# Depthwise convolution of a Conformer module: TensorE's taps first, VectorE's taps in place in their PSUM bank

## The chip, the cores and the metric

The kernel runs on one core of one Trainium2 chip. The metric is the device time of one execution in microseconds (us), the median of several runs. VectorE is DVE in the profile, ScalarE ACT, GpSimd POOL, TensorE PE (its weight loads PEld), SyncE SP.

## What is computed

One inference step of a two-layer decoder: a mixer layer with a mixture of experts, then a Conformer convolution layer with a second mixture of experts, for 512 prompt tokens and 8 samples of one token. The change touches the Conformer convolution alone:

```python
C_WIDTH, C_KERNEL = 1024, 31
def causal_dwconv(x_ext, w):
    return lax.conv_general_dilated(x_ext, w[:, None, :], window_strides=(1,), padding='VALID',
                                    dimension_numbers=('NWC', 'WIO', 'NWC'), feature_group_count=ch)
def conformer_conv(h, conv_buf, w_pw1, b_pw1, w_dw, b_dw, ln_g, ln_b, w_pw2, b_pw2, prompt):
    u = h @ w_pw1 + b_pw1
    a, gate = jnp.split(u, 2, axis=-1)
    u = a * jax.nn.sigmoid(gate)
    ext = jnp.pad(u, ((0, 0), (C_KERNEL - 1, 0), (0, 0)))
    y = causal_dwconv(ext, w_dw) + b_dw
    y = jax.nn.silu(layernorm(y, ln_g, ln_b))
    return y @ w_pw2 + b_pw2, ext[:, -(C_KERNEL - 1):]
```

So for each of 1024 channels, y[n] is a sum of 31 products of a tap weight with a shifted copy of u, and the bias.

## The kernel before, in words

The program is a chain of parts with a barrier of all engines between them: mixer, first experts (`moe_part(0)`), `conv_part` (L1665), second experts (`moe_part(1)`). Inside a part each engine works through its own list in the order written; semaphores (the dictionary `F`) are the only links.

In `conv_part` channels lie on partitions: 8 channel tiles of 128 (c = 0 to 7), each with 512 prompt tokens in the free dimension, all fp32. Per tile:

- **glu on TensorE** (L1756): for each of the halves a and gate, 8 matmuls of 8 columns (the samples, L1764) and 8 of 512 columns (L1767), into the banks 2·(c mod 2) and 2·(c mod 2)+1. From c = 2 on it waits for `u_made`, that VectorE has read those banks for tile c-2. The trace has two records for each fp32 matmul, so a whole glu is four timeline rows: x16 of L1764, x16 of L1767, and both again.
- **sigmoid on ScalarE** (L1877), then **glu on VectorE** (L1931): (a + bias) · sigmoid(gate) goes into `ext`, which has 30 zero columns ahead of the 512.
- **31 taps over three engines.** TensorE takes the last 4 (`taps`, L1770 to L1781): matmuls of a diagonal matrix with a shifted view of `ext`, into bank 5 + c mod 2. VectorE takes the first 20 (`pair_taps`, L1945): y = ext · weight + y, with y in SBUF; the first (L1955) also adds the bias. It goes through two tiles at a time, one instruction of each in turn, and each instruction waits until the last but one is complete. The middle 7 are made by ScalarE (`products`, L1863: one product for each tap, into 3 buffers `term`) and summed by GpSimd into `acc` (L1710, 6 additions a tile).
- **the sum** (`add_taps`, L1934): VectorE adds TensorE's bank to y (L1938, which frees the bank by `taps_used`) and GpSimd's `acc` (L1943, which frees `acc` by `acc_used`). It does so for the pair before, in the middle (j = 10) of the next pair's taps, and for the last pair at the end.

ScalarE's list is sigmoid(0), sigmoid(1), products(0), sigmoid(2), products(1), and so on: a sigmoid stands behind the products of two tiles back. TensorE's list is glu(0), glu(1), then glu(2p), glu(2p+1), taps(2p-2), taps(2p-1) for p = 1 to 3, then taps(6), taps(7).

Behind it the layer norm across channels needs all tiles: `mean(0)` (L1819) waits for `acc_used` of all 8; then norm, swish, the second projection (L1841) and the residual follow for 5 token tiles. SyncE prefetches expert weights into the ring buffer once the last glu has been made (`glu_done`, L1736).

Of the kernel before, what the change touches and what calls it, by code (L numbers as in the profile page):

```python
# [8 lines left out]
NP_, NS_ = 512, 8  # L9
# [73 lines left out]
def build(nc, A, O):  # L83
    f32, i32, u32 = mybir.dt.float32, mybir.dt.int32, mybir.dt.uint32
    ALU = mybir.AluOpType
# [3 lines left out]
    with ctx:  # L89
# [7 lines left out]
        def sem(name):  # L97

            handle = scope[0].enter_context(nc.semaphore(name))
            (lasting if scope[0] is ctx else part_sems).append(handle)  # L100
            return handle
# [33 lines left out]
        P = ctx.enter_context(nc.psum_tensor("psum", [128, 8, 512], f32))  # L135
# [24 lines left out]
        def rows(t):  # L160
            return NS_ if t == TT else 128
# [6 lines left out]
        dve_seq, act_seq, pool_seq = sem("dve_seq"), sem("act_seq"), sem("pool_seq")  # L168
# [1463 lines left out]
        CT = D // 128  # L1632
# [3 lines left out]
        C = {}  # L1636
# [28 lines left out]
        def conv_part():  # L1665
            part_begins()
            F = {n: sem("cv_" + n) for n in """vec_in st_in w1a_in w1b_in w2_in b2_in vec_turned vec_copied st_turned st_used pad_set
                 diag_made glu_done sig_made u_made us_arg us_sig us_made taps_done taps_used out_turned out_copied
                 mean_done centred squared var_done var_made rooted arg_made swish_sig z_made pw_done pw_added biased ys_made ys_summed term_made term_used acc_used""".split()}
            norm = Norm(2, A["norm_mix"][1], C["ht"], C["hn"], C["gain"], AR[:, 0:D], False, lambda e, t: None)  # L1670
            w1 = A["w_pw1"][0].rearrange("(k p) n -> p k n", p=128)
# [1 line left out]
            tap = lambda c, j: vec[:, c, j:j + 1]  # L1673
            bdw, lng, lnb, ba, bg = (vec[:, :, CK + i] for i in range(5))
# [3 lines left out]
            def cols(t):  # L1678
                return slice(t * 128, t * 128 + rows(t))

            with nc.Block() as block:
# [63 lines left out]
                def _(pe):  # L1745
# [10 lines left out]
                    def glu(c):  # L1756
                        if c % 4 == 0:
                            pe.wait_ge(F["w1b_in" if c else "w1a_in"], 32)
                        if c >= 2:
                            pe.wait_ge(F["u_made"], c - 1)  # L1760
                        for g in range(2):
                            for k in range(KT):
                                w = W1[:, k, g * D + c * 128:g * D + (c + 1) * 128]
                                nc.tensor.matmul(P[:, 4, g * 64 + c * NS_:g * 64 + (c + 1) * NS_], w, HT[:, k, NP_:TOK], start=(k == 0), stop=(k == KT - 1))  # L1764
                            for k in range(KT):
                                w = W1[:, k, g * D + c * 128:g * D + (c + 1) * 128]
                                last = nc.tensor.matmul(P[:, 2 * (c % 2) + g, :], w, HT[:, k, 0:NP_], start=(k == 0), stop=(k == KT - 1))  # L1767
                        last.then_inc(F["glu_done"], 1)

                    def taps(c):  # L1770
                        pe.wait_ge(F["u_made"], c + 1)
                        pe.wait_ge(F["diag_made"], c + 1)
                        if c == 0:
                            pe.wait_ge(F["st_used"], CT // 2)
                            pe.wait_ge(F["pad_set"], 1)
                        if c >= 2:
                            pe.wait_ge(F["taps_used"], c - 1)
                        for j in range(TAPS_PE):
                            at = CK - TAPS_PE + j
                            last = nc.tensor.matmul(P[:, 5 + c % 2, :], C["diag"][:, c, j, :], C["ext"][:, c, at:at + NP_], start=(j == 0), stop=(j == TAPS_PE - 1))  # L1780
                        last.then_inc(F["taps_done"], 1)  # L1781
# [11 lines left out]
                    glu(1)  # L1793
                    for p in range(1, CT // 2):
                        glu(2 * p)
                        glu(2 * p + 1)
                        taps(2 * p - 2)
                        taps(2 * p - 1)
                    taps(CT - 2)
                    taps(CT - 1)  # L1800

# [28 lines left out]
                    def project(t):  # L1830
                        r = rows(t)
                        pe.wait_ge(F["z_made"], t + 1)
                        for hf in range(2):
                            g = 2 * t + hf
                            if g == 0:
                                pe.wait_ge(F["w2_in"], 16)
                                pe.wait_ge(F["taps_used"], CT)
                            if g >= 4:
                                pe.wait_ge(F["pw_added"], g - 3)
                            for k in range(CT):  # L1840
                                last = nc.tensor.matmul(P[0:r, 4 + g % 4, :], C["y"][:, k, cols(t)], W2[:, k, hf * 512:(hf + 1) * 512], start=(k == 0), stop=(k == CT - 1))  # L1841
                            last.then_inc(F["pw_done"], 1)
# [4 lines left out]
                    for t in range(NT):  # L1847
                        if t + 2 < NT:
                            mean(t + 2)
                        if t + 1 < NT:  # L1850
                            variance(t + 1)
                        project(t)
# [54 lines left out]
                def _(dve):  # L1907
                    V = nc.vector
                    link = Chain(dve, dve_seq)
# [6 lines left out]
                    for i in range(CT // 2):  # L1916
                        dve.wait_ge(F["st_turned"], i + 1)
                        for c in (2 * i, 2 * i + 1):
                            src = P[:, 5 + i % 3, (c % 2) * 240:(c % 2) * 240 + 240].rearrange("p (b k) -> p b k", b=NS_)
# [7 lines left out]
                    def glu(c):  # L1927
                        if c == 0:
                            dve.wait_ge(n_turned, 3 * HALVES)
                        dve.wait_ge(F["sig_made"], c + 1)  # L1930
                        V.scalar_tensor_tensor(out=C["ext"][:, c, ROW0:ROW0 + NP_], in0=P[:, 2 * (c % 2), :], scalar=vec[:, c, CK + 3:CK + 4], in1=C["sig"][:, c % 2, 0:NP_],  # L1931
                                               op0=ALU.add, op1=ALU.mult).then_inc(F["u_made"], 1)

                    def add_taps(c):  # L1934
                        for x in (c, c + 1):
                            dve.wait_ge(F["taps_done"], x + 1)
                            y = C["y"][:, x, 0:NP_]
                            V.tensor_tensor(y, y, P[:, 5 + x % 2, :], ALU.add).then_inc(F["taps_used"], 1)  # L1938
                        for x in (c, c + 1):
                            y = C["y"][:, x, 0:NP_]  # L1940
                            dve.wait_ge(F["taps_used"], x + 1)
                            dve.wait_ge(F["term_used"], (x + 1) * TAPS_POOL)
                            V.tensor_tensor(y, y, C["acc"][:, x % 2, :], ALU.add).then_inc(F["acc_used"], 1)  # L1943

                    def pair_taps(c):  # L1945

                        dve.wait_ge(F["u_made"], c + 2)
                        for j in range(TAPS_DVE):
                            if c and j == 10:
                                dve.wait_ge(dve_seq, link.n)  # L1950
                                add_taps(c - 2)
                            for x in (c, c + 1):
                                y, src = C["y"][:, x, 0:NP_], C["ext"][:, x, j:j + NP_]
                                if j == 0:
                                    ins = V.tensor_scalar(y, src, tap(x, 0), bdw[:, x:x + 1], ALU.mult, ALU.add)  # L1955
                                else:
                                    ins = V.scalar_tensor_tensor(out=y, in0=src, scalar=tap(x, j), in1=y, op0=ALU.mult, op1=ALU.add)  # L1957
                                link.n += 1
                                ins.then_inc(dve_seq, 1)
                                dve.wait_ge(dve_seq, link.n - 1)  # L1960
                        dve.wait_ge(dve_seq, link.n)

                    glu(0)
                    glu(1)
                    dve.wait_ge(F["pad_set"], 1)
                    pair_taps(0)
                    for p in range(1, CT // 2):
                        glu(2 * p)
                        glu(2 * p + 1)
                        if p == CT // 2 - 1:  # L1970
# [12 lines left out]
                            link(V.tensor_tensor(ys, ys, gs, ALU.add))  # L1983
                            V.tensor_tensor(C["y"][:, :, NP_:TOK], ys, bc(bdw), ALU.add).then_inc(F["ys_made"], 1)
                        pair_taps(2 * p)
                    add_taps(CT - 2)
                    dve.wait_ge(F["acc_used"], CT)

                    def centre(t):
# [73 lines left out]

        moe_part(0)
        conv_part()
        moe_part(1, final=True)

# [33 lines left out]
```

## Time and profile before

| | us |
|---|---|
| runs of before: median (lowest to highest) | 1984.48 (1982.22 to 1987.23) |
| the profiled execution: its own time | 1981.05 |
| its span | 1979.3 |

In the page, TensorE is busy for 1491.3 us (75% of the span), VectorE for 561.0 (28%), ScalarE for 290.4 (15%), GpSimd for 299.7 (15%). These are shares over parts that have different limits: the two mixtures of experts stream weights by DMA, and `conv_part` does not. The timelines are read as start, duration, engine, line, operation, shapes, number of instructions merged, and in brackets the idle time before and what ended it.

### The profile page before, as it was taken

How to read it: one execution, taken by the hardware profiler on the slowest of the kernel's cores; microseconds unless marked ns; L12 is line 12 of the kernel's file. 1: busy time of each engine (PE TensorE's matmuls, PEld its weight loads, DVE VectorE, ACT ScalarE, POOL GpSimd, SP SyncE). 2: the span in 40 equal slices, each digit the busy share in tenths (PEclk: the TensorE clock that was granted, in tenths of full speed). 3: DMA queues.
4: the chain of work that ended last, by engine and by line, in shares of the span. 5: the costliest groups of instructions: out<-in, count | busy, mean ns of one | idle time of the engine just before them, and what ended most of it. 6: DMA issues, size and time to landing. Idle time of an engine off the chain costs nothing. (4 is left out here: it accounts for less than half of the span.)

```text
span 1979.3 us, 21880 instructions
## 1 busy us (share of the span) xinstructions
PE 1491.3 (75%) x8496; PEld 850.9 (43%) x8496; DVE 561.0 (28%) x1100; ACT 290.4 (15%) x569; POOL 299.7 (15%) x379
## 2 busy tenths in 40 slices
PE   6999447794599787777744999289479987777771
PEld 3553234452555444444423555154455544444440
DVE  1023644421511101001022599952331101010104
ACT  2122320102011000000002122231201100000001
POOL 1000010000012111111101464300011111111100
PEclk9999555787599999999985999689569999999995
DMA  7600000125589999999958000300639999999993
GB/s 202 225 24 0 6 2 2 23 22 197 244 354 419 419 420 421 420 421 420 420 225 288 39 0 22 152 0 0 222 145 419 419 421 421 420 420 420 420 394 154
DMA packets 96981, 478.09 MB, mean 242 GB/s; under 512 B 23416, under 2 KB 26504, under 8 KB 47737
## 3 DMA queue, kind: packets, MB, share of 16 engines
q1 hardware_dynamic: 82776, 448.40, 55.8%
q0 software_dynamic: 14144, 28.88, 5.1%
q8 instruction: 38, 0.62, 0.1%
q14 instruction: 23, 0.18, 0.0%
HBM read 467.49 MB, written 28.27 MB: 250 GB/s over the span
## 5 line engine op out<-in xcount | busy, mean ns | idle before, releaser
L1194 PE MATMUL psum<-ring,arena 128*64 128x256 f32 x4096 | 471.1, 384 | 93.5 <-DMA ring<-in_w_expert_up 55.2
L1194 PEld LDWEIGHTS psum<-ring,arena 128*64 128x64 f32 x4096 | 293.6, 138 | 253.4 <-DMA ring<-in_w_expert_up 76.1
L1215 PE MATMUL psum<-ring,arena 128*64 128x512 f32 x1024 | 238.9, 608 | 72.7 <-issue 71.0
L1215 PEld LDWEIGHTS psum<-ring,arena 128*64 128x64 f32 x1024 | 79.0, 139 | 187.8 <-issue 183.9
L1957 DVE SCALAR_TENSOR_TENSOR ring<-arena,ring 128x512 f32<-128x512 f32 x152 | 142.8, 1012 | 0.0
L1297 DVE COPY arena<-psum 128x512 f32<-128x512 f32 x64 | 44.3, 692 | 321.5 <-PE psum L1215 321.5
L1319 POOL COPY arena<-arena 128x1 int32 (+1 forms) x122 | 23.3, 191 | 731.9 <-DVE arena L1297 633.2
L1767 PE MATMUL psum<-arena,ring 128*128 128x512 f32 x256 | 116.5, 609 | 0.0
L1288 DVE TENSOR_TENSOR arena<-psum,arena 128x256 f32<-128x256 f32 x64 | 27.2, 425 | 298.0 <-ACT arena L1260 298.0
L1710 POOL TENSOR_TENSOR ring<-ring 128x512 f32<-128x512 f32 x48 | 86.4, 1802 | 80.6 <-DVE ring L1943 60.8
L1291 DVE TENSOR_TENSOR arena<-arena,psum 128x256 f32<-128x256 f32 x64 | 27.0, 421 | 235.7 <-PE psum L1194 235.7
L1254 ACT ACTIVATE arena<-psum 128x512 f32<-128x512 f32 x64 | 38.2, 597 | 361.1 <-PE psum L1181 361.1
L259 PE MATMUL psum<-keep,arena 128*128 128x128 f32 x128 | 27.1, 401 | 83.1 <-DVE arena L249 83.1
L459 PE MATMUL psum<-ring,arena 128*128 128x512 f32 (+3 forms) x240 | 80.0, 489 | 0.0
L1329 POOL DMA_INDIRECT arena<-h_rows,arena x64 | 66.9, 1046 | 55.0 <-POOL arena L1319 54.1
L622 PE MATMUL psum<-ring 128*128 128x512 f32 (+1 forms) x160 | 72.6, 609 | 0.0
L1767 PEld LDWEIGHTS psum<-arena,ring 128*128 128x128 f32 x256 | 48.4, 194 | 55.2 <-issue 55.2
L1841 PE MATMUL psum<-ring 128*128 128x512 f32 (+1 forms) x160 | 70.4, 598 | 0.0
L1264 ACT ACTIVATE arena<-psum 128x256 f32<-128x256 f32 x64 | 24.6, 384 | 301.6 <-PE psum L1203 301.6
L1326 POOL DMA_INDIRECT y_rows<-arena x58 | 59.5, 1026 | 51.2 <-POOL arena L1319 51.2
L448 PE MATMUL psum<-arena,ring 128*128 128x512 f32 x144 | 64.0, 598 | 0.3 <-ACT arena L234 0.3
L259 PEld LDWEIGHTS psum<-keep,arena 128*128 128x128 f32 x128 | 24.6, 215 | 87.3 <-DVE arena L249 87.0
(370 smaller groups left out, 1434.5 us busy)
## 6 DMA issues: line engine op xcount, KB each, us to landing
ring<-in_w_expert_gate SPq DMA_DIRECT2D x64, 2048.0 KB, 34.1
ring<-in_w_expert_up SPq DMA_DIRECT2D x64, 2048.0 KB, 34.3
ring<-in_w_expert_down SPq DMA_DIRECT2D x64, 2048.0 KB, 34.3
arena<-y_rows SPq DMA_DIRECT2D x16, 512.0 KB, 6.4
ring<-in_w_pw SPq DMA_DIRECT2D x4, 2048.0 KB, 20.9
ring<-in_w_in_mix SPq DMA_DIRECT2D x3, 2048.0 KB, 20.5
ring<-in_w_out_mix SPq DMA_DIRECT2D x1, 4096.0 KB, 28.8
h_rows<-arena POOLq DMA_DIRECT2D x8, 512.0 KB, 3.3
```

The lines of the kernel that those rows point to most:

```text
L259: last = nc.tensor.transpose(P[:, (2 * t + j) % 4, k * 128:(k + 1) * 128], self.HN[:, t % 2, (4 * j + k) * 128:(4 * j + k + 1) * 128], ident)
L448: last = nc.tensor.matmul(P[:, 4 + m % 2, :], WT[:, k, m * 128:(m + 1) * 128], HT[:, k, 0:NP_], start=(k == 0), stop=(k == KT - 1))
L459: last = nc.tensor.matmul(P[0:r, g % 4, 0:hi - lo], HT[:, k, t * 128:t * 128 + r], WN[:, k, lo:hi], start=(k == 0), stop=(k == KT - 1))
L622: last = nc.tensor.matmul(P[0:r, 4 + g % 4, :], M["mix"][:, k, t * 128:t * 128 + r], WO[:, k, hf * 512:(hf + 1) * 512], start=(k == 0), st ...
L1194: last = nc.tensor.matmul(P[q * CAP:(q + 1) * CAP, bank, 0:HF], Q["xt"][:, c, h, :], w[:, h, c, q * HF:(q + 1) * HF], start=(h == 0 and c ...
L1215: last = nc.tensor.matmul(P[q * CAP:(q + 1) * CAP, 4, :], Q["hidt"][:, c, h, :], ring(u)[2][:, h, c, q * HB:(q + 1) * HB], start=(h == 0 a ...
L1326: pool.indirect_dma_start(out=y_half, out_offset=off, in_=Q["yb"][:, u, :], in_offset=None, bounds_check=2 * YROWS - 1, oob_is_err=False). ...
L1329: pool.indirect_dma_start(out=Q["xg"][:, u, :], out_offset=None, in_=h_half, in_offset=off, bounds_check=2 * TOK - 1, oob_is_err=False).th ...
L1710: G.tensor_tensor(acc, old, C["term"][:, m % 3, :], ALU.add).then_inc(F["term_used"], 2 if j == 1 else 1)
L1767: last = nc.tensor.matmul(P[:, 2 * (c % 2) + g, :], w, HT[:, k, 0:NP_], start=(k == 0), stop=(k == KT - 1))
L1841: last = nc.tensor.matmul(P[0:r, 4 + g % 4, :], C["y"][:, k, cols(t)], W2[:, k, hf * 512:(hf + 1) * 512], start=(k == 0), stop=(k == CT - 1))
L1957: ins = V.scalar_tensor_tensor(out=y, in0=src, scalar=tap(x, j), in1=y, op0=ALU.mult, op1=ALU.add)
```

## The change

VectorE no longer accumulates its 20 taps in SBUF. It waits until TensorE's 4 taps of both tiles of the pair are in their banks (`taps_done`), then adds its 20 taps onto them there: 40 SCALAR_TENSOR_TENSOR instructions a pair with `ext` from SBUF as one input, the PSUM bank as the other input and as output (after: L1948). Directly behind them, one instruction for each tile (after: L1937) adds bias, bank and `acc` and writes y to SBUF. It frees bank and `acc` together (`acc_used`; `taps_used` is gone). `add_taps` is thus no longer put off into the next pair. TensorE's list changes from glu(2p), glu(2p+1), taps, taps to glu(2p), taps, taps, glu(2p+1). GpSimd's and ScalarE's lists stay.

```diff
--- before.py
+++ after.py
@@ -1665,7 +1665,7 @@
         def conv_part():
             part_begins()
             F = {n: sem("cv_" + n) for n in """vec_in st_in w1a_in w1b_in w2_in b2_in vec_turned vec_copied st_turned st_used pad_set
-                 diag_made glu_done sig_made u_made us_arg us_sig us_made taps_done taps_used out_turned out_copied
+                 diag_made glu_done sig_made u_made us_arg us_sig us_made taps_done out_turned out_copied
                  mean_done centred squared var_done var_made rooted arg_made swish_sig z_made pw_done pw_added biased ys_made ys_summed term_made term_used acc_used""".split()}
             norm = Norm(2, A["norm_mix"][1], C["ht"], C["hn"], C["gain"], AR[:, 0:D], False, lambda e, t: None)
             w1 = A["w_pw1"][0].rearrange("(k p) n -> p k n", p=128)
@@ -1774,7 +1774,7 @@
                             pe.wait_ge(F["st_used"], CT // 2)
                             pe.wait_ge(F["pad_set"], 1)
                         if c >= 2:
-                            pe.wait_ge(F["taps_used"], c - 1)
+                            pe.wait_ge(F["acc_used"], c - 1)
                         for j in range(TAPS_PE):
                             at = CK - TAPS_PE + j
                             last = nc.tensor.matmul(P[:, 5 + c % 2, :], C["diag"][:, c, j, :], C["ext"][:, c, at:at + NP_], start=(j == 0), stop=(j == TAPS_PE - 1))
@@ -1793,9 +1793,9 @@
                     glu(1)
                     for p in range(1, CT // 2):
                         glu(2 * p)
-                        glu(2 * p + 1)
                         taps(2 * p - 2)
                         taps(2 * p - 1)
+                        glu(2 * p + 1)
                     taps(CT - 2)
                     taps(CT - 1)
 
@@ -1834,7 +1834,7 @@
                             g = 2 * t + hf
                             if g == 0:
                                 pe.wait_ge(F["w2_in"], 16)
-                                pe.wait_ge(F["taps_used"], CT)
+                                pe.wait_ge(F["acc_used"], CT)
                             if g >= 4:
                                 pe.wait_ge(F["pw_added"], g - 3)
                             for k in range(CT):
@@ -1933,32 +1933,24 @@
 
                     def add_taps(c):
                         for x in (c, c + 1):
+                            dve.wait_ge(F["term_used"], (x + 1) * TAPS_POOL)
+                            V.scalar_tensor_tensor(out=C["y"][:, x, 0:NP_], in0=P[:, 5 + x % 2, :], scalar=bdw[:, x:x + 1], in1=C["acc"][:, x % 2, :],
+                                                   op0=ALU.add, op1=ALU.add).then_inc(F["acc_used"], 1)
+
+                    def pair_taps(c):
+
+                        dve.wait_ge(F["u_made"], c + 2)
+                        for x in (c, c + 1):
                             dve.wait_ge(F["taps_done"], x + 1)
-                            y = C["y"][:, x, 0:NP_]
-                            V.tensor_tensor(y, y, P[:, 5 + x % 2, :], ALU.add).then_inc(F["taps_used"], 1)
-                        for x in (c, c + 1):
-                            y = C["y"][:, x, 0:NP_]
-                            dve.wait_ge(F["taps_used"], x + 1)
-                            dve.wait_ge(F["term_used"], (x + 1) * TAPS_POOL)
-                            V.tensor_tensor(y, y, C["acc"][:, x % 2, :], ALU.add).then_inc(F["acc_used"], 1)
-
-                    def pair_taps(c):
-
-                        dve.wait_ge(F["u_made"], c + 2)
                         for j in range(TAPS_DVE):
-                            if c and j == 10:
-                                dve.wait_ge(dve_seq, link.n)
-                                add_taps(c - 2)
                             for x in (c, c + 1):
-                                y, src = C["y"][:, x, 0:NP_], C["ext"][:, x, j:j + NP_]
-                                if j == 0:
-                                    ins = V.tensor_scalar(y, src, tap(x, 0), bdw[:, x:x + 1], ALU.mult, ALU.add)
-                                else:
-                                    ins = V.scalar_tensor_tensor(out=y, in0=src, scalar=tap(x, j), in1=y, op0=ALU.mult, op1=ALU.add)
+                                y, src = P[:, 5 + x % 2, :], C["ext"][:, x, j:j + NP_]
+                                ins = V.scalar_tensor_tensor(out=y, in0=src, scalar=tap(x, j), in1=y, op0=ALU.mult, op1=ALU.add)
                                 link.n += 1
                                 ins.then_inc(dve_seq, 1)
                                 dve.wait_ge(dve_seq, link.n - 1)
                         dve.wait_ge(dve_seq, link.n)
+                        add_taps(c)
 
                     glu(0)
                     glu(1)
@@ -1983,7 +1975,6 @@
                             link(V.tensor_tensor(ys, ys, gs, ALU.add))
                             V.tensor_tensor(C["y"][:, :, NP_:TOK], ys, bc(bdw), ALU.add).then_inc(F["ys_made"], 1)
                         pair_taps(2 * p)
-                    add_taps(CT - 2)
                     dve.wait_ge(F["acc_used"], CT)
 
                     def centre(t):
```

TensorE's list in the built program, from glu(2) on (one row of L1767 is half a glu, L1780 x8 the taps of two tiles). Before:

```order
L1764 MATMUL psum<-arena,ring 128x8 x8
L1767 MATMUL psum<-arena,ring 128x512 x8
L1764 MATMUL psum<-arena,ring 128x8 x8
L1767 MATMUL psum<-arena,ring 128x512 x8
L1764 MATMUL psum<-arena,ring 128x8 x8
L1767 MATMUL psum<-arena,ring 128x512 x8
L1764 MATMUL psum<-arena,ring 128x8 x8
L1767 MATMUL psum<-arena,ring 128x512 x8
L1780 MATMUL psum<-arena,ring 128x512 x8
```

After:

```order
L1764 MATMUL psum<-arena,ring 128x8 x8
L1767 MATMUL psum<-arena,ring 128x512 x8
L1764 MATMUL psum<-arena,ring 128x8 x8
L1767 MATMUL psum<-arena,ring 128x512 x8
L1780 MATMUL psum<-arena,ring 128x512 x8
L1764 MATMUL psum<-arena,ring 128x8 x8
L1767 MATMUL psum<-arena,ring 128x512 x8
L1764 MATMUL psum<-arena,ring 128x8 x8
L1767 MATMUL psum<-arena,ring 128x512 x8
```

The taps of tiles 0 and 1 moved ahead of glu(3). What follows both pieces is glu(4) in each.

VectorE's list, from the first glu of the part on. Before:

```order
L1931 SCALAR_TENSOR_TENSOR arena<-psum,arena,ring 128x512 x2
L1955 TENSOR_SCALAR ring<-arena 128x512 x2
L1957 SCALAR_TENSOR_TENSOR ring<-arena,ring 128x512 x38
L1931 SCALAR_TENSOR_TENSOR arena<-psum,arena,ring 128x512 x2
L1955 TENSOR_SCALAR ring<-arena 128x512 x2
L1957 SCALAR_TENSOR_TENSOR ring<-arena,ring 128x512 x18
L1938 TENSOR_TENSOR ring<-ring,psum 128x512 x2
L1943 TENSOR_TENSOR ring<-ring 128x512 x2
L1957 SCALAR_TENSOR_TENSOR ring<-arena,ring 128x512 x20
```

After:

```order
L1931 SCALAR_TENSOR_TENSOR arena<-psum,arena,ring 128x512 x2
L1948 SCALAR_TENSOR_TENSOR psum<-arena,psum 128x512 x40
L1937 SCALAR_TENSOR_TENSOR ring<-psum,arena,ring 128x512 x2
L1931 SCALAR_TENSOR_TENSOR arena<-psum,arena,ring 128x512 x2
L1948 SCALAR_TENSOR_TENSOR psum<-arena,psum 128x512 x40
L1937 SCALAR_TENSOR_TENSOR ring<-psum,arena,ring 128x512 x2
```

The four additions of a pair (L1938, L1943) became two that stand behind the pair's own taps and ahead of the next pair's glu. The 40 tap instructions stand behind the same glus as before, but behind TensorE's taps too.

## Rows read from the trace of the kernel before

**Rows 1.** The page: span, the tap instructions, and the DMA's slices (40 slices of 49.5 us).

```profile
span 1979.3 us, 21880 instructions
...
DMA  7600000125589999999958000300639999999993
...
L1957 DVE SCALAR_TENSOR_TENSOR ring<-arena,ring 128x512 f32<-128x512 f32 x152 | 142.8, 1012 | 0.0
```

**Rows 2.** Timeline of PE from glu(1) to `mean(0)`.

```profile
1097.23 1.86 PE L1764 MATMUL psum<-arena,ring 128*128 128x8 f32 x16
1098.95 7.11 PE L1767 MATMUL psum<-arena,ring 128*128 128x512 f32 x16
...
1114.55 1.85 PE L1764 MATMUL psum<-arena,ring 128*128 128x8 f32 x16
...
1131.86 1.85 PE L1764 MATMUL psum<-arena,ring 128*128 128x8 f32 x16
...
1149.16 7.03 PE L1780 MATMUL psum<-arena,ring 128*128 128x512 f32 x16
1156.03 1.85 PE L1764 MATMUL psum<-arena,ring 128*128 128x8 f32 x16
...
1232.60 7.03 PE L1780 MATMUL psum<-arena,ring 128*128 128x512 f32 x16
1256.48 8.79 PE L1780 MATMUL psum<-arena,ring 128*128 128x512 f32 x16 [16.84 <-DVE ring L1938]
...
1286.23 5.89 PE L1819 MATMUL psum<-ring,keep 128*128 128x128 f32 x32 [19.21 <-DVE ring L1943]
```

**Rows 3.** Timeline of DVE over the taps.

```profile
1100.82 0.75 DVE L1931 SCALAR_TENSOR_TENSOR arena<-psum,arena,ring 128x512 f32<-128x512 f32 x1
1115.47 0.75 DVE L1931 SCALAR_TENSOR_TENSOR arena<-psum,arena,ring 128x512 f32<-128x512 f32 x1 [13.90 <-ACT ring L1877]
1116.33 2.02 DVE L1955 TENSOR_SCALAR ring<-arena 128x512 f32<-128x512 f32 x2
...
1157.00 12.00 DVE L1957 SCALAR_TENSOR_TENSOR ring<-arena,ring 128x512 f32<-128x512 f32 x18
1169.09 1.29 DVE L1938 TENSOR_TENSOR ring<-ring,psum 128x512 f32<-128x512 f32 x2
1170.29 1.29 DVE L1943 TENSOR_TENSOR ring<-ring 128x512 f32<-128x512 f32 x2
1171.49 25.50 DVE L1957 SCALAR_TENSOR_TENSOR ring<-arena,ring 128x512 f32<-128x512 f32 x20
1197.08 1.41 DVE L1931 SCALAR_TENSOR_TENSOR arena<-psum,arena,ring 128x512 f32<-128x512 f32 x2
...
1239.53 1.41 DVE L1931 SCALAR_TENSOR_TENSOR arena<-psum,arena,ring 128x512 f32<-128x512 f32 x2
1241.04 0.23 DVE L1977 TENSOR_TENSOR arena<-psum,arena 128x64 f32<-128x64 f32 x1
...
1242.49 0.22 DVE L1984 TENSOR_TENSOR ring<-arena 128x64 f32<-128x64 f32 x1
...
1284.80 1.28 DVE L1943 TENSOR_TENSOR ring<-ring 128x512 f32<-128x512 f32 x2
```

**Rows 4.** Windows of the tap instructions (L1957) alone, without and with GpSimd beside them.

```profile
1157.00:1169.00 12.00, 12.00 (x18) 1.00 0.00 0
1171.10:1191.10 20.00, 19.61 (x12) 1.00 0.00 1
```

**Rows 5.** Timeline of POOL: its additions for tiles 0, then 2 and 3.

```profile
1116.80 9.38 POOL L1710 TENSOR_TENSOR ring<-ring 128x512 f32<-128x512 f32 x6 [6.08 <-ACT ring L1871]
...
1171.11 20.03 POOL L1710 TENSOR_TENSOR ring<-ring 128x512 f32<-128x512 f32 x12 [14.32 <-DVE ring L1943]
```

**Rows 6.** Windows: us, PE, PEld, DVE, ACT, POOL busy (instructions), granted PE clock, DMA share, GB/s.

```profile
1239.60:1242.80 3.20, 0.04 (x1) 0.00 (x0) 2.67 (x9) 1.37 (x3) 0.00 (x0) 1.00 1.00 422
1242.80:1256.40 13.60, 0.00 (x0) 0.00 (x0) 13.51 (x22) 0.72 (x2) 0.00 (x0) 0.50 0.86 361
1256.40:1259.80 3.40, 3.32 (x4) 1.51 (x5) 3.40 (x5) 0.51 (x1) 1.99 (x2) 0.50 0.01 2
1073.60:1082.30 8.70, 8.65 (x22) 5.60 (x23) 0.00 (x0) 0.00 (x0) 0.00 (x0) 0.50 1.05 384
1300.00:1385.40 85.40, 82.30 (x256) 39.75 (x256) 31.22 (x42) 18.87 (x21) 0.00 (x0) 0.96 0.00 0
```

**Rows 7.** Timeline of DVE in the layer norm: one pass over 1024 elements.

```profile
1297.79 1.22 DVE L2005 TENSOR_TENSOR ring<-ring,arena 128x1024 f32<-128x1024 f32 x1
```

More of the change, by code:

```diff
@@ L1935, in add_taps @@
                         for x in (c, c + 1):
-                            dve.wait_ge(F["taps_done"], x + 1)
-                            y = C["y"][:, x, 0:NP_]
-                            V.tensor_tensor(y, y, P[:, 5 + x % 2, :], ALU.add).then_inc(F["taps_used"], 1)
-                        for x in (c, c + 1):
-                            y = C["y"][:, x, 0:NP_]
-                            dve.wait_ge(F["taps_used"], x + 1)
                             dve.wait_ge(F["term_used"], (x + 1) * TAPS_POOL)
-                            V.tensor_tensor(y, y, C["acc"][:, x % 2, :], ALU.add).then_inc(F["acc_used"], 1)
+                            V.scalar_tensor_tensor(out=C["y"][:, x, 0:NP_], in0=P[:, 5 + x % 2, :], scalar=bdw[:, x:x + 1], in1=C["acc"][:, x % 2, :],
+                                                   op0=ALU.add, op1=ALU.add).then_inc(F["acc_used"], 1)
                     def pair_taps(c):
                         dve.wait_ge(F["u_made"], c + 2)
+                        for x in (c, c + 1):
+                            dve.wait_ge(F["taps_done"], x + 1)
                         for j in range(TAPS_DVE):
-                            if c and j == 10:
-                                dve.wait_ge(dve_seq, link.n)
-                                add_taps(c - 2)
                             for x in (c, c + 1):
-                                y, src = C["y"][:, x, 0:NP_], C["ext"][:, x, j:j + NP_]
-                                if j == 0:
-                                    ins = V.tensor_scalar(y, src, tap(x, 0), bdw[:, x:x + 1], ALU.mult, ALU.add)
-                                else:
-                                    ins = V.scalar_tensor_tensor(out=y, in0=src, scalar=tap(x, j), in1=y, op0=ALU.mult, op1=ALU.add)
+                                y, src = P[:, 5 + x % 2, :], C["ext"][:, x, j:j + NP_]
+                                ins = V.scalar_tensor_tensor(out=y, in0=src, scalar=tap(x, j), in1=y, op0=ALU.mult, op1=ALU.add)
                                 link.n += 1
```

## The prediction

> **What bounds the kernel now.** I read the page first. The slices of the DMA are full in both expert parts and empty around the convolution [rows 1], so time there is not hidden by the weight stream. Between 1300 and 1385 us no DMA runs at all [rows 6]; the weights that SyncE prefetches are there long before the second experts begin, and they begin only when the convolution layer has ended. A microsecond won or lost before `mean(0)` is a microsecond of the kernel.
>
> Then the timelines. `mean(0)` on TensorE starts at 1286.23, released by VectorE's last L1943 [rows 2, 3]. VectorE has no gaps from 1157 on; TensorE is without a gap too from 1097 to 1239.6. A glu is 17.3 us of TensorE (1097.23 to 1114.55), the taps of two tiles 6.9 (1149.16 to 1156.03) [rows 2]. Before, both engines were nearly full, side by side.
>
> VectorE runs at two speeds. 18 tap instructions take 12.0 us, 0.667 us each, while GpSimd rests; in the 20 us in which GpSimd sums its 12 terms, only 12 go through, 1.67 us each [rows 4, 5]. A pair of tiles costs 42.5 us (from L1931 at 1197.08 to L1931 at 1239.53 [rows 3]) against 40 · 0.667 + 4 · 0.6 + 1.4 = 30.5 without the neighbour, so about 12 us of each pair are contention between VectorE and GpSimd.
>
> **What the change removes.** The tap instruction reads one operand from SBUF, not two, and writes PSUM. No VectorE instruction in this trace writes PSUM, so its price is bounded by neighbours. L1931 reads PSUM and writes SBUF: two in 1.41 us, 0.66 each [rows 3]. The SBUF form is 0.667, and an addition with a PSUM input costs as much as one with two SBUF inputs (L1938, L1943: two in 1.29, start to start 0.60) [rows 3]. Lower bound 0.60. If the write to PSUM kept the tail of one instruction from lying over the next, the whole duration of L1931 would count, 0.75. Upper bound: if reading and writing the same bank could not go together, one more pass over 512 elements; 1024 elements take 1.22 us [rows 7] where 512 take some 0.6, hence 1.27. I take 0.667, the row of the same operation and size. The waits on the last but one instruction cost nothing: two chains alternate, and a duration of 0.75 us [rows 3] fits into two starts, 1.33.
>
> The table of op costs in the Trainium skill, "VectorE: DVE Perf Modes", section "The TRN2 errata", gives 62 cycles (65 ns) more to a VectorE operation that reads PSUM than to one within SBUF. By it a tap would cost 0.73 and the sum would be 10 us longer; the pairs L1931/L1957 and L1938/L1943 show no such difference.
>
> GpSimd's share of the contention: tiles 0 took 9.4 us, a pair 20.0 [rows 5]. I keep these. That the taps no longer slow down beside it is an assumption from the rows, since every slow tap there has two SBUF inputs; its price if wrong is below. The Trainium skill, "SBUF — State Buffer", section "Who interferes with whom", says that a VectorE instruction with at most one SBUF input, outside its 2-port modes, does not contend with GpSimd. By this rule that term is nothing; no row of before tests it with a two-input instruction.
>
> A pair is then 40 · 0.667 + 2 · 0.66 = 28.0 us on VectorE.
>
> **What it adds: a ring of waits.** Follow the lists. VectorE may start pair p only when taps(2p) and taps(2p+1) are done. These stand on TensorE behind glu(2p+2). That glu waits for `u_made` of tile 2p, which VectorE makes behind its pair p-1. So at each change of pair VectorE finishes, makes glu(2p), and stands idle while TensorE, itself idle until then, does a whole glu and then the taps. Before, VectorE went on with the next pair at once.
>
> The start. glu(2) on TensorE ends at 1131.86 as before [rows 2]; taps(0) and (1) follow, now ahead of glu(3): 1131.86 + 6.9 + 0.2 for the release = 1138.9. Before, VectorE began its taps at 1116.33 [rows 3]. That is 22.6 us of start given away.
>
> Transitions into pairs 1 and 2: VectorE's glu 0.75, TensorE's glu 17.3, two taps 6.9, release 0.2, and the clock. TensorE will have stood still for about 12 us (glu(3) ends at 1138.8 + 17.3 = 1156.1, the wait at 1167.7). The rows show what such a stop does: after 1239.6 the granted clock stays at full for 3.2 us, falls to half (1.2 GHz), and is still half for the first 3.4 us of work [rows 6]; the 16 records of L1780 take 8.79 instead of 7.03, 1.8 more [rows 2]. glu(0), which begins as these glus do with 8-column matmuls, ran 8.7 us at half clock [rows 6], 4.35 lost. I take 4.4, the row of the same work. Each transition: 0.75 + 17.3 + 6.9 + 0.2 + 4.4 = 29.6 us.
>
> Transition into pair 3: no glu is left between; taps(6) need only VectorE's two glus and the free bank. 0.75 + 6.9 + 0.2 and 1.8 for the clock = 9.7 us. The sample work of VectorE before it (six small instructions, 1.6 us [rows 3]) lies beside the taps, and glu(7) on TensorE beside pair 2.
>
> **The sum.** 1138.9 + 4 · 28.0 + 2 · 29.6 + 9.7 = 1319.8 against 1286.1: **+33.7 us**. Read as gain and loss: some 48 us of contention go, and the two separate additions a pair; 22.6 of start, 59.2 and 9.7 of transitions come.
>
> The covers. ScalarE and GpSimd: products of tile 2p start at the transition with `acc_used` and `u_made`, those of 2p+1 stand behind the sigmoid that waits for the same TensorE glu. So a pair's sums are ready some 22 + 10 = 32 us after the transition begins, and add_taps needs them at 29.6 + 26.7 = 56. Pair 3 has no glu in between: 20 us from 1291, needed at 1318. Not on the path, but the cover of pair 3 is thin only if GpSimd slows by half. The sigmoid for glu(2p+1) on VectorE stands behind products of the pair before, done long ago. The weight prefetch starts at about 1272 instead of 1232.6; it was over within 21 us and has until the second experts, 100 us later. Behind `mean(0)` nothing changes: its 19 us of TensorE idle before remains about 26.
>
> The profiled execution took 1981.05 us, which gives 2014.8; the median of the runs is 3.4 higher, so I forecast **2018 us** there (+33.7 on 1984.48).
>
> **The rivals.**
>
> *Contention stays* (the change does not do what it says). GpSimd works beside the taps for some 3 us in pairs 0, 1 and 2 and some 13 in pair 3; each such stretch loses 60% of VectorE's work: 22 · 0.6 = +13. Time 2031. For: nothing in the trace separates the read from the write. Against: the slow taps all have two SBUF inputs. Chance 6%. It decides little, since the ring of waits has pulled the two engines apart already.
>
> *In-place PSUM is slow*: 1.27 a tap, 160 · 0.6 = +96, some 2114 us. For: unmeasured here, and one bank is read and written in the same instruction. Against: L1931 and L1938 at full rate from PSUM. Chance 10%.
>
> *The other side: the transitions are hidden.* If glu(4) and glu(6) ran under VectorE's taps as before, only the taps would stand in the gap: 33.7 - 2 · (17.3 + 4.4) = -9.7, or 1975 us. The contention that is gone would then pay for the later start. It decides at the question whether `u_made` of tile 2p can be had before pair p-1 is over. VectorE's list says no: the glu stands behind the 40 taps and their sums. Chance 3% for having misread the lists. With taps at 0.60 us and the clock losses at 1.8 each the forecast is still +17.8, so no choice among the bounds gives a gain.
>
> **How the numbers follow.** Forecast case (the ring, taps between 0.60 and 0.75): 80%. Its low end is 33.7 - 160 · 0.067 - 2 · 2.6 = +17.8, 2002. Its high end takes 0.75 (160 · 0.083 = 13) and the contention (13) together: 33.7 + 26, 2044. That also holds the first rival, so 2002 to 2044 holds about 86%; the slow bank (10%) is left out above and the hidden transitions below. About 0.3% (6 us) is what a measurement of this kernel can tell from no change. Faster by more than that: 0.03. Within: 0.02, for a misread transition with dearer taps. Slower: 0.95.
>
> **What would show it.** In the profile after: VectorE's first L1948 at about 1139; two stretches of some 28 us of VectorE idle before the taps, released by TensorE's L1780, and one shorter than 10; TensorE waiting about 12 us on VectorE's L1931 before glu(4) and glu(6), at half clock when it resumes; taps of one duration whether GpSimd works or not; `mean(0)` 34 us later and the rest of the timeline shifted by the same. Wrong if VectorE goes from pair to pair without those gaps, if L1948 is far from 0.667 from start to start, or if the shift is not carried to the end.

## The result, and the profile after

The changed kernel takes 2015.38 us (median of 4 runs, 2014.71 to 2017.81); the kernel before, run beside it, 1984.17 (1982.22 to 1987.23). The ratio is 1.0158 [1.0140, 1.0176], so the change costs some 31 us. The profiled execution takes 2015.04 (span 2013.3), 34.0 more than that of before.

The page after. VectorE is busy for less time than before (513.3 against 561.0 us), GpSimd too (274.0 against 299.7); the kernel is slower all the same.

```profile
span 2013.3 us, 21865 instructions
...
PE 1499.0 (74%) x8496; PEld 856.2 (43%) x8496; DVE 513.3 (25%) x1092; ACT 289.5 (14%) x569; POOL 274.0 (14%) x379
...
L1948 DVE SCALAR_TENSOR_TENSOR psum<-arena,psum 128x512 f32<-128x512 f32 x160 | 105.7, 749 | 85.8 <-PE psum L1780 85.8
```

160 taps take 105.7 us, where 152 took 142.8 [rows 1], but VectorE now stands idle for 85.8 us before them, for TensorE's taps. The timeline of DVE shows where:

```profile
1099.85 0.75 DVE L1931 SCALAR_TENSOR_TENSOR arena<-psum,arena,ring 128x512 f32<-128x512 f32 x1
1114.49 0.75 DVE L1931 SCALAR_TENSOR_TENSOR arena<-psum,arena,ring 128x512 f32<-128x512 f32 x1 [13.89 <-ACT ring L1877]
1138.05 26.43 DVE L1948 SCALAR_TENSOR_TENSOR psum<-arena,psum 128x512 f32<-128x512 f32 x40 [22.80 <-PE psum L1780]
1164.57 1.41 DVE L1937 SCALAR_TENSOR_TENSOR ring<-psum,arena,ring 128x512 f32<-128x512 f32 x2
1165.89 1.40 DVE L1931 SCALAR_TENSOR_TENSOR arena<-psum,arena,ring 128x512 f32<-128x512 f32 x2
1194.64 26.43 DVE L1948 SCALAR_TENSOR_TENSOR psum<-arena,psum 128x512 f32<-128x512 f32 x40 [27.34 <-PE psum L1780]
...
1222.49 1.40 DVE L1931 SCALAR_TENSOR_TENSOR arena<-psum,arena,ring 128x512 f32<-128x512 f32 x2
1251.91 26.43 DVE L1948 SCALAR_TENSOR_TENSOR psum<-arena,psum 128x512 f32<-128x512 f32 x40 [28.02 <-PE psum L1780]
...
1290.62 26.43 DVE L1948 SCALAR_TENSOR_TENSOR psum<-arena,psum 128x512 f32<-128x512 f32 x40 [7.68 <-PE psum L1780]
```

And the timeline of PE around the first transition, and `mean(0)`:

```profile
1148.11 7.11 PE L1767 MATMUL psum<-arena,ring 128*128 128x512 f32 x16
1166.79 3.55 PE L1764 MATMUL psum<-arena,ring 128*128 128x8 f32 x16 [11.56 <-DVE arena L1931]
1170.19 8.79 PE L1767 MATMUL psum<-arena,ring 128*128 128x512 f32 x16
1178.82 1.85 PE L1764 MATMUL psum<-arena,ring 128*128 128x8 f32 x16
1180.52 7.11 PE L1767 MATMUL psum<-arena,ring 128*128 128x512 f32 x16
1187.47 7.03 PE L1780 MATMUL psum<-arena,ring 128*128 128x512 f32 x16
...
1280.55 9.93 PE L1780 MATMUL psum<-arena,ring 128*128 128x512 f32 x16 [11.47 <-DVE arena L1931]
...
1318.69 6.22 PE L1819 MATMUL psum<-ring,keep 128*128 128x128 f32 x32 [26.46 <-DVE ring L1937]
```

The two engines wait for each other in turn: TensorE 11.6 us for VectorE's glu (L1931), then VectorE 27.3 us for TensorE's glu(4) and the taps behind it. Two windows (columns as in [rows 6]) show the clock at the restart, half for 6.8 us, then full:

```profile
1166.80:1173.60 6.80, 6.80 (x20) 4.88 (x21) 0.50 (x1) 4.59 (x7) 5.00 (x4) 0.50 0.01 2
1173.70:1187.00 13.30, 13.30 (x44) 6.88 (x43) 0.00 (x0) 0.00 (x0) 2.52 (x2) 1.00 0.00 0
```

What stands ahead of the convolution is some us longer or shorter from one execution to the next (VectorE's first L1931 starts between 1099.85 and 1107.49 us in the traces of this document), so stretches are compared by length, from VectorE's first L1931 to `mean(0)`. Before: 1286.23 - 1100.82 = 185.4 us [rows 2, 3]. After: 1318.69 - 1099.85 = 218.8, **+33.4**, nearly all of the 34.0 that the profiled execution lost.

### The profile page after: what moved, and what is told of

Same layout as the page of the kernel before. It is cut to its first block and busy times, and to the rows that moved or that the text cites. A ratio compares the mean times of both kernels' runs of the same rounds, so it can differ in the third digit from the quotient of the medians.

```text
span 2013.3 us, 21865 instructions
## 1 busy us (share of the span) xinstructions
PE 1499.0 (74%) x8496; PEld 856.2 (43%) x8496; DVE 513.3 (25%) x1092; ACT 289.5 (14%) x569; POOL 274.0 (14%) x379
## 5 line engine op out<-in xcount | busy, mean ns | idle before, releaser
L1948 DVE SCALAR_TENSOR_TENSOR psum<-arena,psum 128x512 f32<-128x512 f32 x160 | 105.7, 749 | 85.8 <-PE psum L1780 85.8
L1767 PE MATMUL psum<-arena,ring 128*128 128x512 f32 x256 | 120.5, 626 | 0.0
L1254 ACT ACTIVATE arena<-psum 128x512 f32<-128x512 f32 x64 | 38.2, 597 | 361.4 <-PE psum L1181 361.4
L1710 POOL TENSOR_TENSOR ring<-ring 128x512 f32<-128x512 f32 x48 | 60.8, 1268 | 129.3 <-ACT ring L1871 123.5
L1767 PEld LDWEIGHTS psum<-arena,ring 128*128 128x128 f32 x256 | 50.1, 201 | 57.7 <-issue 57.7
```

The costliest lines, as they stand in the source:

```text
L1710: G.tensor_tensor(acc, old, C["term"][:, m % 3, :], ALU.add).then_inc(F["term_used"], 2 if j == 1 else 1)
```

## The experiments

Each was run beside the kernel before. Ratios are to before, with their 95% intervals.

**1. TensorE's order alone**, on the kernel before:

```diff
                         glu(2 * p)
-                        glu(2 * p + 1)
                         taps(2 * p - 2)
                         taps(2 * p - 1)
+                        glu(2 * p + 1)
```

> The kernel before with TensorE's new order alone (taps ahead of glu(2p+1)); VectorE still accumulates in SBUF and waits for no taps. My theory: the order costs next to nothing by itself, since VectorE needs glu(3) at about 1156 instead of 1154 and the weights of the order are hidden later; +0 to +3 us on before (1984 to 1987). Rival (the order is what slows the change, as it pushes each odd glu back by 6.9 us): +7 a pair, +20 us or more.

Measured: 1988.52 us, ratio 1.0018 [1.0008, 1.0029], +3.6 us, slightly more than the 0 to 3 expected. The order by itself is a small loss; the rival's 20 us fall. A part of that loss is the clock: TensorE waits only 1.88 us for VectorE before glu(4), but behind that stop the granted clock falls (0.63 on average from 1200.30 to 1205.00, 0.78 from there to 1212.50) and this glu takes 20.8 us instead of 17.3. The delay reaches VectorE in its last pair:

```profile
1246.26 0.75 DVE L1931 SCALAR_TENSOR_TENSOR arena<-psum,arena,ring 128x512 f32<-128x512 f32 x1 [3.45 <-ACT ring L1877]
```

What makes the order dear in the change is that VectorE must wait for TensorE's taps in front of its own; run 5 shows it.

**2. The contention in the kernel before**, priced by taking GpSimd's work away. It leaves out 504 of the 512 columns of GpSimd's sum, so it serves for timing only:

```diff
-                            G.tensor_tensor(acc, old, C["term"][:, m % 3, :], ALU.add).then_inc(F["term_used"], 2 if j == 1 else 1)
+                            G.tensor_tensor(acc[:, 0:8], old[:, 0:8], C["term"][:, m % 3, 0:8], ALU.add).then_inc(F["term_used"], 2 if j == 1 else 1)
```

> The kernel before, with GpSimd's additions over 8 of 512 columns, so nearly all of GpSimd's sum is left out. It prices the contention in the kernel before. If all of it were on the path, 48 us would go (1936). My theory: with GpSimd out of the way VectorE would need 30.5 us a pair, but TensorE needs 2 glus and 2 taps a pair, 41.5 us, and takes its place as the bound; the gain is only what lies in the last pair and in a slower start: about -19 us, 1965.

Measured: 1966.56 us, ratio 0.9908 [0.9892, 0.9923], -18 us. Its timeline of DVE: the taps that took 25.5 us [rows 3] take 13.3, and most of what they gain is waited for at the next sigmoid, whose glu TensorE has not made yet.

```profile
1165.41 13.33 DVE L1957 SCALAR_TENSOR_TENSOR ring<-arena,ring 128x512 f32<-128x512 f32 x20
1178.83 0.75 DVE L1931 SCALAR_TENSOR_TENSOR arena<-psum,arena,ring 128x512 f32<-128x512 f32 x1
1190.68 0.75 DVE L1931 SCALAR_TENSOR_TENSOR arena<-psum,arena,ring 128x512 f32<-128x512 f32 x1 [11.10 <-ACT ring L1877]
```

From 1190.68 to 1232.17, the same row a pair later, are 41.5 us: TensorE's two glus and two taps. So taking the contention out of the kernel before, and nothing else, is worth 18 us and not the 48 of the prediction. In the traces the contention itself is some 44 us: the groups of 20 taps behind the additions lose 12.2 us each, but the first pair, with 38 taps in 30.3 us against 25.3 here, loses 5.1, and the taps of L1955 lose 2.4. VectorE's waits for sigmoids grow from 4.5 to 28.9 us, so 24 of the 44 come back. The stretch to `mean(0)` shrinks by 19.3 us, and 12.1 of them lie in the last pair, where no glu of TensorE is left for VectorE to wait for.

**3. The same edit on the changed kernel.**

> The changed kernel with GpSimd's additions over 8 of 512 columns, so nearly all of GpSimd's sum is left out. Theory (taps with one SBUF input do not contend, GpSimd is off the path): no change, 2015 within 2 us, and tap instructions of the same duration and spacing, 0.66. Rival (the taps still contend where GpSimd works beside them): 5 to 13 us faster.

Measured: 2017.77 us, ratio 1.0163 [1.0149, 1.0177], the same as the changed kernel's 1.0158. The tap groups take 26.43 us as before the edit:

```profile
1294.20 26.43 DVE L1948 SCALAR_TENSOR_TENSOR psum<-arena,psum 128x512 f32<-128x512 f32 x40 [7.95 <-PE psum L1780]
```

GpSimd is off the path and does not slow the taps. The stretch to `mean(0)` is even 1.9 us longer in this trace: at the three restarts of TensorE, glu(4), glu(6) and the last taps take 21.7, 22.0 and 10.2 us, against 20.7, 21.5 and 9.9 in the trace of the changed kernel. That is how far the clock's part varies between two executions.

**4. TensorE kept busy in its three waits**, on the changed kernel:

```diff
                         glu(2 * p + 1)
+                        for _ in range(13):
+                            nc.tensor.matmul(P[:, 7, :], ident, HT[:, 0, 0:NP_], start=True, stop=True)
```

> The changed kernel with 13 matmuls of 512 columns into the unused bank 7 behind glu(3), glu(5) and glu(7), 11.2 us each time, so TensorE works through its three waits. It prices the clock. Theory: glu(4), glu(6) and the last taps take 17.3, 17.3 and 6.9 instead of 20.7, 21.5 and 9.8 us, together -10.4 us, 2005. Rival (the waits alone cost, and the clock loss lies beside something): no change.

Measured: 2008.79 us, ratio 1.0116 [1.0101, 1.0132]. The timeline of PE (L1800 are the added matmuls) shows both halves of glu(4) at full speed:

```profile
1158.85 11.32 PE L1800 MATMUL psum<-arena,keep 128*128 128x512 f32 x26
1170.58 1.92 PE L1764 MATMUL psum<-arena,ring 128*128 128x8 f32 x16 [0.41 <-DVE arena L1933]
1172.36 7.11 PE L1767 MATMUL psum<-arena,ring 128*128 128x512 f32 x16
```

VectorE's three idles shrink from 27.3, 28.0 and 7.7 us to 24.0, 24.0 and 4.9, together 10.1, as expected, and the stretch to `mean(0)` shrinks by the same. The whole kernel gained less than the 10.4 us expected: the ratios differ by 0.0042, 8 us, and by their intervals it could be some 4 to 13. In the stretch the clock is 10.1 of the 33.4 us, by the ratios a quarter of the loss; useless matmuls win it back.

**5. The ring of waits opened**, on the changed kernel:

```diff
-                        glu(2 * p)
                         taps(2 * p - 2)
                         taps(2 * p - 1)
+                        glu(2 * p)
                         glu(2 * p + 1)
```

> The changed kernel with TensorE's list as glu(0), glu(1), taps(0), taps(1), glu(2), glu(3), taps(2), taps(3) and so on: taps directly behind the two glus of their own pair. Then no glu of the next pair stands between a pair of VectorE and its taps, and VectorE starts at about 1121. Theory (the ring of waits and the late start are what cost): TensorE sets the pace, 41.5 us a pair; the last taps end 6.9 + 1.7 us behind glu(7), mean(0) at about 1274 instead of 1286 before: -12 us on before, 1972. Rival (taps in PSUM with the wait for TensorE are slow in themselves, whatever the order): still slower than before, 1995 or more.

Measured: 1973.28 us, ratio 0.9937 [0.9924, 0.9950]. This is the run that decides: the same taps in PSUM with the same wait for TensorE, and 42 us less than the change, only from where taps stand in TensorE's list. VectorE's groups of taps begin 41.5 us apart, TensorE's pace, with 5.5 us or less of waiting for L1780 in front of each:

```profile
1128.39 26.43 DVE L1948 SCALAR_TENSOR_TENSOR psum<-arena,psum 128x512 f32<-128x512 f32 x40 [5.50 <-PE psum L1780]
...
1169.87 26.43 DVE L1948 SCALAR_TENSOR_TENSOR psum<-arena,psum 128x512 f32<-128x512 f32 x40 [5.50 <-PE psum L1780]
...
1211.36 26.43 DVE L1948 SCALAR_TENSOR_TENSOR psum<-arena,psum 128x512 f32<-128x512 f32 x40 [5.50 <-PE psum L1780]
...
1252.84 26.43 DVE L1948 SCALAR_TENSOR_TENSOR psum<-arena,psum 128x512 f32<-128x512 f32 x40 [3.71 <-PE psum L1780]
```

The other wait of each round, some 6.2 us for the sigmoid of the second tile (L1877), is one for TensorE's glu too. The edit does two things at once, and the trace tells them apart: the stretch is 173.4 us instead of 218.8, and of these 45.4 us, 17.3 are the earlier first tap (20.9 us behind the first L1931 instead of 38.2) and 28.1 the transitions between pairs.

**6. TensorE unloaded**, on variant 5:

```diff
-        TAPS_PE, TAPS_POOL = 4, 7
+        TAPS_PE, TAPS_POOL = 1, 10
```

(GpSimd makes only the one diagonal matrix of each tile; the room for them stays that of 4 taps, since other buffers lie over it).

> The same list, and TensorE takes 1 tap, GpSimd 10, VectorE 20 (instead of 4, 7, 20). With the ring gone TensorE is the bound, and a tap costs it 0.86 us a tile. Theory: a pair at 37.2 us instead of 41.5 (2.6 us of taps and of waiting for the sigmoid behind each pair of glus), mean(0) at about 1257: -29 us on before, 1956. Rival (GpSimd's 9 additions of 1.39 us, with products of the second tile behind the next sigmoid, become the bound): a wait on VectorE's sum of 3 to 5 us a pair, gain only some 15 us.

Measured: 1953.45 us, ratio 0.9844 [0.9831, 0.9857], -31 us. The rival's wait is there, but in the slack. The timeline of DVE:

```profile
1158.89 26.43 DVE L1948 SCALAR_TENSOR_TENSOR psum<-arena,psum 128x512 f32<-128x512 f32 x40 [1.32 <-PE psum L1780]
1185.41 0.75 DVE L1937 SCALAR_TENSOR_TENSOR ring<-psum,arena,ring 128x512 f32<-128x512 f32 x1
1190.78 0.75 DVE L1937 SCALAR_TENSOR_TENSOR ring<-psum,arena,ring 128x512 f32<-128x512 f32 x1 [4.62 <-POOL ring L1710]
1191.44 0.74 DVE L1931 SCALAR_TENSOR_TENSOR arena<-psum,arena,ring 128x512 f32<-128x512 f32 x1
1194.13 0.75 DVE L1931 SCALAR_TENSOR_TENSOR arena<-psum,arena,ring 128x512 f32<-128x512 f32 x1 [1.94 <-ACT ring L1877]
1196.20 26.43 DVE L1948 SCALAR_TENSOR_TENSOR psum<-arena,psum 128x512 f32<-128x512 f32 x40 [1.32 <-PE psum L1780]
```

4.6 us for GpSimd, and still 1.9 for a sigmoid behind it: TensorE comes last, with 37.3 us a pair. In the last pair of this run GpSimd adds beside the taps for nearly all of their time, one row of each engine, and they are no slower:

```profile
1233.88 26.42 DVE L1948 SCALAR_TENSOR_TENSOR psum<-arena,psum 128x512 f32<-128x512 f32 x40
1234.32 25.06 POOL L1710 TENSOR_TENSOR ring<-ring 128x512 f32<-128x512 f32 x18 [6.28 <-ACT ring L1871]
```

**7. Tile by tile**, with the split of variant 6; the core of the edit:

```diff
                                 w = W1[:, k, g * D + c * 128:g * D + (c + 1) * 128]
                                 nc.tensor.matmul(P[:, 4, g * 64 + c * NS_:g * 64 + (c + 1) * NS_], w, HT[:, k, NP_:TOK], start=(k == 0), stop=(k == KT - 1))
+                            if g == int(c == 1) and c:
+                                taps(c - 1)
...
-                        for x in (c, c + 1):
+                        for x in (c,):
...
-                                dve.wait_ge(dve_seq, link.n - 1)
+                                dve.wait_ge(dve_seq, link.n)
...
-                            products(c - 1)
+                        products(c)
```

> As the last one, but VectorE goes tile by tile (each tap waits for the one before), TensorE's tap of tile c-1 stands inside glu(c) behind its first 8 small matmuls, and ScalarE makes the products of tile c directly behind sigmoid(c). Theory: a dependent tap costs its duration and a release, 0.75 + 0.05 = 0.80 us, so a tile 17.6 us of VectorE against 18.2 of TensorE; the tail behind the last glu shrinks from 31 to about 19 us: mean(0) at about 1249, -37 us on before, 1948. Rival (the dependent chain costs 0.9 or more a tap, VectorE becomes the bound): 19.6 us a tile, -21 us, no better than in pairs.

Measured: 1954.10 us, ratio 0.9847 [0.9834, 0.9860]: as fast as variant 6, 6 us short of what I expected. The dependent chain costs what I took (timeline of DVE):

```profile
1186.29 15.80 DVE L1943 SCALAR_TENSOR_TENSOR psum<-arena,psum 128x512 f32<-128x512 f32 x20 [1.29 <-PE psum L1782]
...
1204.82 15.80 DVE L1943 SCALAR_TENSOR_TENSOR psum<-arena,psum 128x512 f32<-128x512 f32 x20 [1.29 <-PE psum L1782]
```

One row of PE, the tap in front of the second of these:

```profile
1203.59 1.13 PE L1782 MATMUL psum<-arena,ring 128*128 128x512 f32 x2 [0.20 <-DVE arena L1926]
```

15.8 us for 20 taps is 0.79 each, but tiles come 18.5 us apart, and not 17.6. The expectation left out a small ring of waits: VectorE makes the glu of a tile (L1926), TensorE makes its one tap of that tile (L1782), and only then VectorE's taps start. VectorE is busy for 17.2 us a tile and waits 1.3 for that tap; TensorE, with 18.3 us of its own work, waits 0.2 us for VectorE's glu. So neither engine's own work sets the pace, but VectorE's with TensorE's tap in its round. The first two intervals and the last are longer still (19.5, 19.2, 19.2), and from the first tile's taps to the last one's it takes 131.9 us instead of 7 times 17.6, which is 123.2. These 8.7 us more are, within 0.4, what the stretch to `mean(0)` is too long by: 156.7 us against an expected 148.4.

**8. The split of variant 6 on the kernel before** (the edit of 6 alone):

> The kernel before (VectorE accumulates in SBUF, its own order) with the split of the fastest variant: TensorE 1 tap, GpSimd 10, VectorE 20. It tells whether that gain comes from the split alone or needs the taps in PSUM. Theory: GpSimd's 18 additions a pair at 1.67 us slow 18 of VectorE's taps, a pair costs 18 * 1.67 + 22 * 0.667 + 3.8 = 48.5 us instead of 42.5: +6 us a pair, about 2007. Rival (the split alone is what helps, since TensorE has 5.2 us less a pair): faster than before by 10 us or more.

Measured: 2008.49 us, ratio 1.0119 [1.0101, 1.0137], +23 us. The timeline of DVE of this run:

```profile
1163.75 1.41 DVE L1931 SCALAR_TENSOR_TENSOR arena<-psum,arena,ring 128x512 f32<-128x512 f32 x2
...
1180.62 31.54 DVE L1957 SCALAR_TENSOR_TENSOR ring<-arena,ring 128x512 f32<-128x512 f32 x20
1212.26 1.41 DVE L1931 SCALAR_TENSOR_TENSOR arena<-psum,arena,ring 128x512 f32<-128x512 f32 x2
```

A pair costs 48.5 us, to the tenth. With the taps in SBUF the split is a loss of 23 us; with the taps in PSUM and a fitting order the same split is a gain of 18 to 20 us, from variant 5 (12 us ahead of the kernel before) to variant 6 (31 ahead). The in-place form is worth having; the change put it in an order that could not use it.

## Why the prediction was right, step by step

The stretch to `mean(0)` was to grow by 33.7 us and grew by 33.4; 2018 us stood against 2015.4, where the medians moved by 31.2. By the prediction's own terms:

| step | predicted | measured |
|---|---|---|
| first L1931 to the first tap | 38.1 | 38.2 |
| a pair on VectorE | 28.0 | 27.8 |
| transitions into pairs 1, 2 | 29.6 each | 28.8, 29.4 |
| transition into pair 3 | 9.7 | 10.9 |
| price of a tap in PSUM | 0.667 (0.60 to 1.27) | 0.66 |

- **In-place PSUM is slow**: fell. 40 taps in 26.43 us are 0.66 each. The estimate from the table of the Trainium skill ("VectorE: DVE Perf Modes", section "The TRN2 errata") was 0.73. The 62 cycles more that the table gives an operation with a PSUM source do not show in this trace, at this size and in this form.
- **Contention stays**: fell. Taps take 26.43 us in pair 3, where GpSimd works beside them for 9 us, and in pair 1, where it does so for 3; in run 6 they take 26.42 with GpSimd beside them for 25. The rule of the Trainium skill, "SBUF — State Buffer", section "Who interferes with whom", that a VectorE instruction with at most one SBUF input, outside the 2-port modes, does not contend with GpSimd, agrees with these rows, and with run 3, which takes GpSimd away.
- **The other side, hidden transitions**: fell for the change, and run 5 shows that its mechanism was sound. With the glus out of the gap the kernel beats the one before, by 12 us.
- **The clock**: restarts cost 3.4, 4.2 and 2.9 us against 4.4, 4.4 and 1.8; run 4 puts all three on the path. Their sum, 10.5 against 10.6, is closer than the parts, and that is luck: in run 3 the same three cost 4.4, 4.7 and 3.2.
- **What was off**: the reading of gain and loss beside the sum. Its terms, 48 and 4.3 us gained, 22.6, 59.2 and 9.7 lost, give +39 and not +33.7. The contention before was some 44 us, not four times 12: in the first pair VectorE lost only 5.1 us to it, and 2.4 more on the taps of L1955. It also waited there for a sigmoid:

```profile
1118.27 30.32 DVE L1957 SCALAR_TENSOR_TENSOR ring<-arena,ring 128x512 f32<-128x512 f32 x38
...
1153.92 0.75 DVE L1931 SCALAR_TENSOR_TENSOR arena<-psum,arena,ring 128x512 f32<-128x512 f32 x1 [4.49 <-ACT ring L1877]
```

  These 4.5 us go as well, and so do, as terms of their own, the glus of three pairs (4.2) and the sample work (1.6), which after the change lie inside the transitions. That makes 58.6 us gained against 91.5 lost, +32.9. The sum did not need this reading, as it was walked along the new path. Run 2's 18 are another quantity, since there 24 of the 44 come back as waits for TensorE, whose 41.5 us a pair stood right behind VectorE's 42.5. In the changed kernel the waits for TensorE are terms of their own, and whoever had put 18 in place of 44 would have counted them twice.
- **A reading that was off and did no harm**: the prediction takes from the rows that every slow tap has two SBUF inputs. The two L1955 of the first pair have one, and take 2.02 us beside GpSimd's first addition [rows 3], against 1.00 in a later pair, without GpSimd, and in all pairs of run 2:

```profile
1198.53 1.00 DVE L1955 TENSOR_SCALAR ring<-arena 128x512 f32<-128x512 f32 x2
```

  So one SBUF input is not enough by itself to be free of contention; the taps in the changed kernel are, by their own rows. Which property of L1955 makes the difference was not tried. GpSimd's own price was off as well: 8.3 us a tile instead of 9.4 to 10.

## What to carry to other kernels

When an operation is moved in front of another engine's work, write down both engines' lists and follow one round: what stands in front of the producer, and does that wait for the consumer? Here one glu in the wrong place turned a gain of 12 us into a loss of 31. And before you give the whole duration of a contention as the gain of removing it, ask which engine is next: if it needs nearly as long, most of the gain is only waited away (24 of some 44 us in run 2).

## What was not expected

- TensorE can lose more by a stop than the stop lasts: in run 1 it stood still for 1.88 us and the glu behind it took 3.5 us longer, at a lower granted clock. In run 6, of three stops of 0.70 us each, one was followed by a glu that took 1.7 us longer, and two cost nothing. What decides was not tried.
- Contention cost both sides: GpSimd's addition takes 1.39 us with the taps in PSUM (6 in 8.3 us) and 1.67 beside taps in SBUF [rows 5], where each engine's instruction went once in 1.67 us. Run 8 fits this to the tenth of a microsecond with 18 instead of 12 additions.
- The two did not always take turns. In the first pair of the kernel before, GpSimd's first addition of tile 1 was held for 15.6 us while VectorE's taps went at 0.65 to 0.67. Its timeline, one row of each engine:

```profile
1133.28 5.38 DVE L1957 SCALAR_TENSOR_TENSOR ring<-arena,ring 128x512 f32<-128x512 f32 x8
1134.11 15.62 POOL L1710 TENSOR_TENSOR ring<-ring 128x512 f32<-128x512 f32 x1 [7.92 <-ACT ring L1871]
```

In run 8 the same addition was not held: from 1137.03 on, 9 additions of tile 1 took 14.8 us beside the same taps. What decides between turns and standing aside was not tried.

- A chain of taps on one tile, each waiting for the one before, costs only 0.79 us a tap against 0.66 for two tiles in turn (run 7), so going in pairs buys less than it seems.
